# GpSimd makes the low half of every other unit of weights in the recurrent heads

**Trace summary.** One profiled execution on the slowest core, in us unless ns is written; L12 is line 12 of the kernel. 1 busy time (PEld: TensorE's weight loads), 2 busy tenths in 40 slices (PEclk: granted clock), 3 DMA queues, 4 the chain that ended last, 5 costly groups with the idle time before them and its releaser, 6 DMA issues.

```text
span 2167.0 us, 35660 instructions
## 1 busy us (share of the span) xinstructions
PE 2004.6 (93%) x15123; PEld 1602.1 (74%) x15123; DVE 1277.2 (59%) x2187; ACT 820.3 (38%) x1262; POOL 0.2 (0%) x4
## 2 busy tenths in 40 slices
PE   6998888889999997799999999999998698999997
PEld 5876556557788786588888888888887585787876
DVE  6623776445547565477777777777677633433433
ACT  4363433433324343433344333333343423322323
POOL 0000000000000000000000000000000000000000
PEclk9999998899999999899999999999999699999999
DMA  5330311325444323121121111122111041232221
GB/s 170 88 88 30 99 60 60 107 86 167 136 133 120 97 86 92 29 61 58 50 59 50 53 57 50 50 59 59 50 56 53 11 125 50 58 88 84 82 80 47
DMA packets 286640, 164.68 MB, mean 76 GB/s; under 512 B 6316, under 2 KB 283538, under 8 KB 286482
## 3 DMA queue, kind: packets, MB, share of 16 engines
q1 hardware_dynamic: 285972, 162.22, 25.4%
q10 hardware_dynamic: 510, 0.18, 0.0%
HBM read 160.29 MB, written 2.10 MB: 75 GB/s over the span
## 4 chain that ended last, share of the span: by engine, by line
PE 75%; DVE 15%; issue 5%; ACT 4%; DMA 1%; ACTq 0%; DVEq 0%; SPq 0%
PE bank L448 18%; PE bank L450 18%; PE bank L449 18%; DVE KC L1869 2%; DVE QQ L1875 2%; DVE QC L1871 2%; PE bank L465 2%; PE bank L467 1%; PE bank L466 1%; PE bank L941 1%; PE bank L852 1%; PE bank L869 1%; DVE MC L1900 1%; DVE PP L1889 1%; PE bank L431 1%
## 5 line engine op out<-in xcount | busy, mean ns | idle before, releaser
L1477 DVE TENSOR_TENSOR wl<-stage,wh 128x1024 fp32r<-128x1024 f32 (+1 forms) x248 | 301.1, 1215 | 597.8 <-ACT wh L1006 597.7
L448 PE MATMUL bank<-hh,wh 128*128 128x512 f32 x1400 | 576.0, 411 | 23.0 <-DVE hl L1495 12.8
L1006 ACT ACTIVATE wh<-stage 128x1024 fp32r<-128x1024 f32 (+1 forms) x248 | 260.4, 1051 | 783.5 <-PE bank L450 537.9
L450 PE MATMUL bank<-hh,wl 128*128 128x512 f32 x1400 | 549.8, 393 | 0.0
L449 PE MATMUL bank<-hl,wh 128*128 128x512 f32 x1400 | 549.1, 392 | 0.0
L448 PEld LDWEIGHTS bank<-hh,wh 128*128 128x128 f32 x1400 | 264.4, 189 | 89.1 <-issue 28.5
L450 PEld LDWEIGHTS bank<-hh,wl 128*128 128x128 f32 x1400 | 264.3, 189 | 57.8
L449 PEld LDWEIGHTS bank<-hl,wh 128*128 128x128 f32 x1400 | 265.4, 190 | 47.5 <-issue 0.7
L448 PE MATMUL bank<-gh,wh 128*128 128x512 f32 x432 | 171.7, 398 | 17.2 <-DVE gl L1769 7.2
L450 PE MATMUL bank<-gh,wl 128*128 128x512 f32 x432 | 169.8, 393 | 0.0
L449 PE MATMUL bank<-gl,wh 128*128 128x512 f32 x432 | 169.7, 393 | 0.0
(11 more groups left out here) (335 smaller groups left out, 2663.2 us busy)
## 6 DMA issues: line engine op xcount, KB each, us to landing
stage<-in_hg_w_in SPq DMA_DIRECT2D x80, 512.0 KB, 3.6
stage<-in_ada_w SPq DMA_DIRECT2D x48, 512.0 KB, 3.9
stage<-in_w_up SPq DMA_DIRECT2D x44, 512.0 KB, 5.0
stage<-in_ft_w_in SPq DMA_DIRECT2D x32, 512.0 KB, 3.9
stage<-in_w_in SPq DMA_DIRECT2D x28, 512.0 KB, 3.8
stage<-in_w_down SPq DMA_DIRECT2D x16, 512.0 KB, 4.0
stage<-in_hg_w_out SPq DMA_DIRECT2D x16, 512.0 KB, 4.0
stage<-in_ft_w_out SPq DMA_DIRECT2D x16, 512.0 KB, 3.8
```

The source lines that it names most:

```text
L448: pe.matmul(bank[t % NLIN][:], wh[:, s, k, :], xh[:, k, :], start=a, stop=False)
L450: mm = pe.matmul(bank[t % NLIN][:], wl[:, s, k, :], xh[:, k, :], start=False, stop=b)
L1006: do(A.activation(wh[:, l % NSPLIT, 0:nk, :], stage[:, u["slot"], 0:nk, :], ACT.Copy), "hi_ready")
L1477: do(X.tensor_tensor(wl[:, l % NSPLIT, 0:nk, :], stage[:, u["slot"], 0:nk, :], wh[:, l % NSPLIT, 0:nk, :].bitcast(F32), ALU.subtract), f"s ...
```

**Starting point.**

| what | value |
|---|---|
| time, median of 3 runs | 2170.27 us (2167.84 to 2172.71) |
| profiled execution, own time | 2168.77 us |
| span of that execution | 2167.0 us |
| busy: TensorE, VectorE, ScalarE, GpSimd | 2004.6, 1277.2, 820.3, 0.2 us |
| in 200 us of the heads (1233 to 1433 us from the start): TensorE, VectorE, ScalarE | 196, 148.52, 78.84 us |
| `wl` on VectorE, 128x1024: all 248 of the program | 301.1 us, 1215 ns on average |

**Reference program.**

```python
HG_HEADS, HG_HEAD_DIM = 16, 128        # width 2048, input width 1024
p = (h @ w_in).reshape(B, N, 5, HG_HEADS, HG_HEAD_DIM)    # 5 streams for each head
q = silu(p[0]);  f = lb + (1 - lb) * sigmoid(p[1:3])       # two directions
k, g, v, z = 1 - f, log(f), p[3], p[4]
...
# chunk_scan, forward and backward, for 256 context tokens and then 512 latent ones:
# S_t = diag(exp g_t) S_{t-1} + k_t v_t^T,   o_t = S_t^T q_t
...
y = rms_norm(o_forward + o_backward, norm_g) * silu(z)     # then @ w_out
```

**Modification.** GpSimd gets a program of its own. For every other unit of the heads, from the fourth unit of the stage to its last, it waits for the high half and makes the low half; VectorE skips those units. A unit's place in its head alternates, since a head has five units: where a head has its first, third and fifth place on GpSimd, the next has its second and fourth. These are 39 units of 128x1024 values (80 units less the first three, every other one). The operation, its inputs, its output and the semaphore that it raises are the same.

```diff
+        HEAD_UNITS = range(tiles[T_HG][0] + NSPLIT, tiles[T_HO][0], 2)
...
+        @block.gpsimd
+        def _(pool):
+            do = Own(pool, "pool_chain")
+            for l in HEAD_UNITS:
+
+                u = lin_units[l]
+                pool.wait_ge(S("hi_ready"), l + 1)
+                do(nc.gpsimd.tensor_tensor(wl[:, l % NSPLIT, :, :], stage[:, u["slot"], :, :],
+                                           wh[:, l % NSPLIT, :, :].bitcast(F32), ALU.subtract),
+                   f"stage_free{u['slot']}", u["load"] + 1)
...
             def weight_low(l):
 
-                if l >= n_lin:
+                if l >= n_lin or l in HEAD_UNITS:
                     return
```

**Estimate beforehand.** The prediction took TensorE to bound the heads, touched only through level 6's wait. Losses of 0 to 9.8 us at first places and 0 to 4 us at second places gave 2175.5 us, 8 times in 10 between 2164 and 2188 us.

**After the run.** Run time went up by 0.76%.

| | median, us | lowest to highest, us | ratio to before, 95% interval |
|---|---|---|---|
| before | 2171.49 (4 runs) | 2167.84 to 2172.87 | |
| after | 2187.93 (4 runs) | 2184.49 to 2190.15 | 1.0076 (1.0058 to 1.0093) |

The change makes the kernel 16.4 us slower. The profiled execution took 2190.15 us, with a span of 2188.3 us against 2167.0 us before: 21.3 us more, as it is the slowest of the four.

The account below looks back on a forecast made before the run.

Parts of the forecast that it names:

- TensorE bounds the heads: In the heads, TensorE was taken as the bound, busy 196 of 200 us.
- the wait at level 6: Level 6 waits 0.70 us for MC in each of four heads; the only place VectorE holds TensorE that bears on the change.
- GpSimd's operation stops VectorE's two-input operations: In the levels, VectorE operations with two SBUF inputs and a GpSimd operation reading SBUF block each other; no row showed it.
- GpSimd's duration: Time of GpSimd's low-half operation, estimated without a row at once to twice VectorE's 1.22 us.
- The loss at the first place of a head: VectorE, held up among the early levels, loses 0 to 1.22 us more than now, 0 to 9.8 us over 8 heads.
- The loss at the second place: The operation moves from behind the levels into them; slack for most of it, 0 to 4 us added.
- the sum: Losses at first and second places together: 0 to 14 us more, nearer the lower middle.
- The way to the other side: Both engines run side by side, the 0.70 us waits vanish, 2164.7 us; faster by over 0.2% was given 0.23.

**Why the prediction was right in direction and short in size.**

**The main cause.** In 8 of the 16 heads, those whose first place is GpSimd's, its subtraction reads two operands from SBUF, starts in the middle of VectorE's dense work for the levels and stops VectorE's next operation until it is done: `QQ` takes 2.89 us instead of 0.69 us. VectorE stands for these 2.20 us, 1.07 us more than the 1.13 us that its own subtraction took there. Level 6 of the pair products then waits 1.78 us instead of 0.70 us, and after that gap TensorE in most of these heads ran some 3.5 us at 1.2 instead of 2.4 GHz, which costs 1.60 us more. With these eight operations moved behind the levels, and all else as in the change, the kernel took 2160.79 us instead of 2187.93 us (before: 2170.1 us, measured again beside these runs). With them alone on GpSimd it took 2183.93 us.

**That TensorE bounds the heads, and that the change bears on it only through the wait at level 6: right.** Taking 47.5 us of subtractions off VectorE brought no time by itself. Where GpSimd took the second and fourth unit of a head, the head took 49.94 us, as before (49.91 us).

**That GpSimd's operation stops VectorE's two-input operations: right.** The trace shows 0.69 us becoming 2.89 us, and the experiment in which GpSimd only wrote zeros there left VectorE's operations at 0.68 and 0.69 us (2165.56 us, with the other 31 operations back on VectorE). The Trainium skill says on "SBUF — State Buffer", "Who interferes with whom", that a VectorE instruction with two SBUF inputs contends with a GpSimd instruction that reads SBUF and not with one that only writes. The runs here agree, by these numbers. VectorE's operations with an input in PSUM kept their time (`MC` 0.73 us for two, `sz` 0.69 us). What the prediction didn't have is that a VectorE operation with one tensor as input can be held too: the pair of `sgc` took 1.77 instead of 0.73 us.

**GpSimd's duration, estimated at once to twice VectorE's 1.22 us: just over the upper end.** It measured 2.36 to 2.79 us, 2.52 us on average, the longer ones being those that start while a VectorE operation runs. The Trainium skill's "GPSIMD Engine Reference", section "Elementwise — side-by-side cycle accounting", gives a ratio of 1.96 to VectorE for an addition of 2048 values; here the undisturbed ones have 2.40 / 1.22 = 1.97.

**The loss at the first place of a head, put at 0 to 1.22 us: right.** It measured 1.07 us in seven heads; in the first, level 6 waited 1.07 instead of 0.34 us, 0.73 us more. That is 8.2 us in 8 heads.

**The loss at the second place, put at 0 to 4 us in all: too high.** There the subtraction moved from behind the levels into them, and `PP` is held up (2.01 us), but level 6 still waits 0.70 to 0.71 us and level 7 still comes 3.34 us after it.

**The step that failed: the sum priced a late level 6 (the one behind such a held operation) by its delay alone**, 0 to 14 us in all and nearer the lower middle, hence 2175.5 us against 2187.93 us measured. What it put at nothing, without a reason, is TensorE's clock after the longer gap. In the profiled execution the granted clock fell from 2.4 to 1.2 GHz in 7 of these 8 heads, 7 x 1.60 = 11.2 us beside the 8.2 us of the delays. From level 6 of the first head's scan to that of the last, this adds up: 7 late levels x (1.07 + 1.60) = 18.7 us, measured 18.77 us. With the same delay on VectorE and the gap filled by unused matmuls, the clock fell in none of the 8 heads of the profiled execution and the kernel took 2181.71 us, even though these matmuls ran over by about 2 us.

**That 2187.93 us still lies in the range, 2164 to 2188 us, is luck.** It lies 0.07 us below the upper end, two of the four runs lie above it (2189.65 and 2190.15 us), and the width of the range came from delays of VectorE, not from the clock.

**The way to the other side, 2164.7 us when nobody is disturbed: right as a mechanism, though not for the change as it was.** Two runs went that way, with GpSimd's eight operations at the first places moved behind the levels (2160.79 us) or made to write zeros and read nothing (2165.56 us). In both, the 0.70 us waits of those heads are gone.

**What stays open.** The moved version gained 9.3 us, more than the 0.70 us in each of 8 heads account for; their 5.6 us lie just outside the interval of 6.1 to 13.0 us, and in its one profiled execution the heads, from the first level 6 to the last, are 5.63 us shorter than before. Why the clock falls after one gap and not after another of the same 1.77 us wasn't found out: with the eight first places alone on GpSimd it stayed after the first four such gaps and fell after the last three. How far the filled gap itself kept the clock up thus rests on one profile and five times that fit it.

**What to carry to other kernels.**

Work given to GpSimd is not off VectorE when both take their inputs from SBUF, as here: VectorE stood for 2.20 us of GpSimd's 2.79 us, about twice the 1.13 us that the work took on VectorE itself. So choose its moment, not only its engine: look in the timeline for a stretch where VectorE is idle, reads from PSUM, or does what nothing waits for, and hang GpSimd's start on a semaphore that opens there. And when a delay opens a gap on a TensorE that was running without one, read the granted clock behind the gap before you price it by its length.

**What was not expected of the hardware.**

A VectorE operation that is held up by GpSimd counts as busy in the profile: 47.5 us of subtractions left VectorE, and its busy time rose by 5.6 us. And the clock is no fixed price: after idle gaps of 1.77 to 1.78 us TensorE fell to 1.2 GHz in 7 of 7 heads of one execution of the change, and in 3 of 7 of one with the eight first places alone on GpSimd; after 0.70 us in the profiled execution of the kernel before it never did at this place.
